# Up and gate products of the feed-forward as plain fp32 matmuls

### What does this kernel compute?

```python
def swiglu(h, w1, w3, w2):
    return (jax.nn.silu(h @ w1) * (h @ w3)) @ w2
...
x = x + m                                        # m: the mixer's output
x = x + swiglu(rmsnorm(x, norm_ffn[l]), w1[l], w3[l], w2[l])
```

### What was edited?

The two float32r parts of the weights and of the input go, with the halves' sum. TensorE multiplies the landed fp32 weights by the fp32 input, 136 columns, one product for each pair; it waits for the landing and not for the split. A slot of F counts as consumed when TensorE has read it. GpSimd's scaling by the inverse root moves to VectorE, which reads PSUM directly and multiplies.

```diff
-        hx = at(RES, "hx", [P, KD, 2, N], F32R)
-        w_hi = [at(first, f"w_hi{s}", [P, 2048], F32R) ...
-        w_lo = [at(first + 2048, f"w_lo{s}", [P, 2048], F32R) ...
+        hx = at(RES, "hx", [P, KD, N])
...
 def consumed(u):
-            if kind == "F":
-                return wlo_done, i + 1
...
             # GpSimd
-            pool.wait_ge(rso_act, 2)
-            for q in range(FT // 2):
-                pool.wait_ge(sum_done, q + 1)
-                nc.gpsimd.tensor_tensor(uu[q % 2][:], uu[q % 2][:], rso[:].unsqueeze(1).broadcast_to([P, 4, N]),
-                                        ALU.mult).then_inc(uu_done, 1)
...
             # ScalarE: weight_hi(0) to weight_hi(21) go, and
-                nc.scalar.activation(tmp[q % 2][:], halves_of(q)[1], ACT.Copy).then_inc(tmp_act, 1)
...
             # VectorE: weight_lo(0) to weight_lo(21) and the lo part of hx go, and
+            dve.wait_ge(rso_act, 2)
             for q in range(FT // 2):
-                dve.wait_ge(tmp_act, q + 1)
+                dve.wait_ge(pe_own, OWN_AT[group_unit(f"H{q}")] + 1)
+                bank = GROUPS[G[f"H{q}"]][1]
...
-                nc.vector.tensor_tensor(uu[q % 2][:], halves_of(q)[0], tmp[q % 2][:], ALU.add).then_inc(sum_done, 1)
+                nc.vector.tensor_tensor(uu[q % 2][:], ps[:, bank:bank + 4, 0:N], rso[:].unsqueeze(1).broadcast_to([P, 4, N]),
+                                        ALU.mult).then_inc(sum_done, 1)
...
             # TensorE
-                        pe.wait_ge(wlo_done, 2 * q + e + 1)
-                        hi, lo = (x[(2 * q + e) % 3][:].rearrange("p (k n) -> p k n", k=KD) for x in (w_hi, w_lo))
+                        u = us[e]
+                        pe.wait_ge(*landed(u))
+                        w = by_k(u, KD)
...
-                                        pe.wait_ge(hlo_done, k // 2 + 1)
-                                    c = slice(P * t, P * (t + 1))
-                                    last = split_product(bank + 2 * e + t, hi[:, k, c], lo[:, k, c],
-                                                         hx[:, k].rearrange("p t n -> p (t n)"), k == 0, k == KD - 1)
+                                        pe.wait_ge(h_done, k // 2 + 1)
+                                    last = mm(ps[:, bank + 2 * e + t, 0:N], w[:, k, P * t:P * (t + 1)], hx[:, k],
+                                              start=k == 0, stop=k == KD - 1)
```

More of the change, by code:

```diff
@@ L270, in build @@
         t1 = at(RES + 8112, "t1", [P, KD, N])
-        hx = at(RES, "hx", [P, KD, 2, N], F32R)
-        w_hi = [at(first, f"w_hi{s}", [P, 2048], F32R) for s, first in enumerate((XH, XH + 4096, KT))]
-        w_lo = [at(first + 2048, f"w_lo{s}", [P, 2048], F32R) for s, first in enumerate((XH, XH + 4096, KT))]
-        tmp = [at(RES + 10832 + 544 * s, f"tmp{s}", [P, 4, N]) for s in range(2)]
+        hx = at(RES, "hx", [P, KD, N])
         uu = [at(RES + 9200 + 544 * s, f"uu{s}", [P, 4, N]) for s in range(2)]
@@ L315, in build @@
         x1_done, xg_done = sem("x1_done"), sem("xg_done")
-        silu_act, hid_done, uu_done = sem("silu_act"), sem("hid_done"), sem("uu_done")
-        whi_act, wlo_done, hlo_done = sem("whi_act"), sem("wlo_done"), sem("hlo_done")
-        tmp_act, sum_done = sem("tmp_act"), sem("sum_done")
+        silu_act, hid_done = sem("silu_act"), sem("hid_done")
+        sum_done = sem("sum_done")
         y_done = sem("y_done")
@@ L380, in consumed @@
             return pe_own, OWN_AT[u] + 1
-        def halves_of(q):
-            b = GROUPS[G[f"H{q}"]][1]
-            return ps[:, b:b + 4, 0:N], ps[:, b:b + 4, N:NN]
         def low_rank_read(i):
@@ L797, in _ @@
             gate(1)
[L799 to L804, removed]
             gate(2)
-            weight_hi(0)
             gate(3)
-            weight_hi(1)
             for p in range(4):
@@ L813, in _ @@
                 for k in (2 * p, 2 * p + 1):
-                    inst = nc.scalar.activation(hx[:, k, 0], x1[:, k], ACT.Copy, scale=pv[:, V_GFFN + k:V_GFFN + k + 1])
+                    inst = nc.scalar.activation(hx[:, k], x1[:, k], ACT.Copy, scale=pv[:, V_GFFN + k:V_GFFN + k + 1])
                     if k % 2 == 0:
@@ L818, in _ @@
                         inst.then_inc(h_done, 1)
-            weight_hi(2)
-            weight_hi(3)
             act.wait_ge(pe_sso, 1)
@@ L824, in silu @@
             def silu(q):
-                act.wait_ge(uu_done, q + 1)
+                act.wait_ge(sum_done, q + 1)
                 if q >= 2:
@@ L831, in _ @@
             for q in range(FT // 2):
[L832 to L836, removed]
-                nc.scalar.activation(tmp[q % 2][:], halves_of(q)[1], ACT.Copy).then_inc(tmp_act, 1)
[L838 to L842, removed]
+                silu(q)
             act.preload_act_table_set(EXP_LN)
@@ L1163, in _ @@
             settle()
[L1164 to L1169, removed]
             gated(0)
@@ L1173, in _ @@
             gated(2)
-            weight_lo(0)
             take("G3", ga[:, 6:8])
             gated(3)
-            dve.wait_ge(pe_own, OWN_AT[U["G", 2]] + 1)
-            weight_lo(1)
             def residual(p):
@@ L1183, in residual @@
                 nc.vector.tensor_tensor(x1[:, c], group_ps(f"O{p}"), xo[:, c], ALU.add).then_inc(x1_done, 1)
-            residual(0)
             for p in range(4):
[L1187 to L1197, removed]
+                residual(p)
             def hidden(q):
@@ L1201, in hidden @@
                 nc.vector.tensor_tensor(hid[:, 2 * q:2 * q + 2], sl[q % 2][:], uu[q % 2][:, 1::2], ALU.mult).then_inc(hid_done, 1)
-            weight_lo(2)
+            dve.wait_ge(rso_act, 2)
             for q in range(FT // 2):
-                if q < FT // 2 - 1:
-                    weight_lo(2 * q + 3)
-                dve.wait_ge(tmp_act, q + 1)
+                dve.wait_ge(pe_own, OWN_AT[group_unit(f"H{q}")] + 1)
+                bank = GROUPS[G[f"H{q}"]][1]
                 if q >= 2:
                     dve.wait_ge(hid_done, q - 1)
-                nc.vector.tensor_tensor(uu[q % 2][:], halves_of(q)[0], tmp[q % 2][:], ALU.add).then_inc(sum_done, 1)
-                if q < FT // 2 - 2:
-                    weight_lo(2 * q + 4)
+                nc.vector.tensor_tensor(uu[q % 2][:], ps[:, bank:bank + 4, 0:N], rso[:].unsqueeze(1).broadcast_to([P, 4, N]),
+                                        ALU.mult).then_inc(sum_done, 1)
                 if q:
@@ L1271, in group_free @@
                         pe.wait_ge(grp, f + 1)
-            def split_product(bank, hi, lo, h, first, last):
-                mm(ps[:, bank, 0:NN], hi, h, start=first, stop=False)
-                return mm(ps[:, bank, 0:N], lo, h[:, 0:N], start=False, stop=last)
             def own_unit(name, u, acts, between=None):
```

### What did one profiled run look like?

How to read it: one execution, slowest core, us unless ns; L and a number is a source line. 1 busy time by engine, 2 the same in 40 slices (tenths; PEclk the granted TensorE clock), 3 DMA queues, 4 the chain that set the end, 5 groups by cost and what they waited for, 6 DMA issues and landing times.

```text
span 379.0 us, 7020 instructions; the slowest of 8 cores (375.8 to 379.0 us)
## 1 busy us (share of the span) xinstructions
PE 370.9 (98%) x3040; PEld 351.5 (93%) x3040; DVE 186.5 (49%) x278; ACT 168.9 (45%) x258; POOL 53.5 (14%) x69
## 2 busy tenths in 40 slices
PE   8999999999999999999999999999999999999994
PEld 7899989889999988888888989999999999999994
DVE  0676777695737312124101124689787878311113
ACT  1785899884754031211200145357765666120000
POOL 0000000002109940000000030051211121110010
PEclk9999999999999999999998999999999999999998
DMA  7979634300687505323102699769999997639201
GB/s 187 317 258 259 243 107 173 105 7 0 227 271 261 202 3 210 110 104 105 57 16 97 195 310 330 316 179 331 328 332 358 343 323 260 202 112 304 85 2 59
DMA packets 12432, 72.84 MB, mean 192 GB/s; under 512 B 1520, under 2 KB 1904, under 8 KB 5360
## 3 DMA queue, kind: packets, MB, share of 16 engines
q1 hardware_dynamic: 12096, 71.53, 56.2%
q0 software_dynamic: 160, 0.79, 0.5%
q10 hardware_dynamic: 144, 0.07, 0.1%
HBM read 71.03 MB, written 1.34 MB: 191 GB/s over the span
## 4 chain that ended last, share of the span: by engine, by line
PE 95%; DVE 3%; issue 1%; DVEq 0%; ACT 0%; POOL 0%; POOLq 0%
PE ps L1275 16%; PE ps L1249 12%; PE ps L1250 11%; PE ps L1285 11%; PE ps L1251 11%; PE ps L1640 11%; PE ps L1276 6%; PE ps L1595 3%; PE ps L1336 3%; PE ps L1481 2%; PE ps L1485 1%; PE ps L1330 1%; PE ps L1303 1%; DVE kb L1055 1%; DVE hx L1192 1%
## 5 line engine op out<-in xcount | busy, mean ns | idle before, releaser
L1275 PE MATMUL ps<-hx,w_hi 128*128 128x272 f32 x352 | 83.8, 336 | 0.2 <-DVE hx L1192 0.2
L1276 PE MATMUL ps<-hx,w_lo 128*128 128x136 f32 x352 | 79.6, 226 | 0.0
L1276 PEld LDWEIGHTS ps<-hx,w_lo 128*128 128x128 f32 x352 | 67.2, 191 | 0.0
L1275 PEld LDWEIGHTS ps<-hx,w_hi 128*128 128x128 f32 x352 | 66.3, 188 | 0.4 <-DVE hx L1192 0.4
L1168 DVE TENSOR_TENSOR w_lo<-raw,w_hi 128x2048 fp32r<-128x2048 f32 x22 | 53.5, 2435 | 17.9 <-ACT w_hi L804 17.9
L804 ACT ACTIVATE w_hi<-raw 128x2048 fp32r<-128x2048 f32 x22 | 42.0, 1911 | 14.2 <-PE ps L1276 10.7
L1249 PE MATMUL ps<-x_hi,res_hi 128*128 128x256 f32 x144 | 41.9, 291 | 0.5 <-DVE x_lo L867 0.5
L1285 PE MATMUL ps<-hl,raw 128*128 128x136 f32 x352 | 42.0, 280 | 0.0
L1285 PEld LDWEIGHTS ps<-hl,raw 128*128 128x128 f32 x352 | 41.2, 190 | 0.2 <-issue 0.2
L1640 PE MATMUL ps<-hid,raw 128*128 128x136 f32 x352 | 41.0, 279 | 0.0
L1640 PEld LDWEIGHTS ps<-hid,raw 128*128 128x128 f32 x352 | 40.8, 190 | 0.0
(11 more groups left out here) (258 smaller groups left out, 570.1 us busy)
## 6 DMA issues: line engine op xcount, KB each, us to landing
raw<-in_F SPq DMA_DIRECT2D x22, 1024.0 KB, 12.8
raw<-in_D SPq DMA_DIRECT2D x8, 1024.0 KB, 5.8
raw<-in_R SPq DMA_DIRECT2D x4, 1024.0 KB, 11.7
raw<-in_V SPq DMA_DIRECT2D x4, 1024.0 KB, 5.8
raw<-in_S SPq DMA_DIRECT2D x8, 512.0 KB, 4.3
raw<-in_G SPq DMA_DIRECT2D x4, 1024.0 KB, 6.5
raw<-in_O SPq DMA_DIRECT2D x4, 1024.0 KB, 14.2
raw<-in_T SPq DMA_DIRECT2D x8, 448.0 KB, 4.5
```

What stands on the lines that cost most here:

```text
L1275: mm(ps[:, bank, 0:NN], hi, h, start=first, stop=False)
L1276: return mm(ps[:, bank, 0:N], lo, h[:, 0:N], start=False, stop=last)
```

### How long did it take before?

| what | value |
|---|---|
| time, median of 3 runs | 380.84 us (380.67 to 380.84) |
| the profiled execution's own time | 380.78 us |
| its span on the slowest core | 379.0 us (cores: 375.8 to 379.0) |
| PE busy | 370.9 us, 98% |
| DVE / ACT / POOL busy | 186.5 / 168.9 / 53.5 us |
| chain that ended last: PE's share | 95% |
| HBM read | 71.03 MB |

### What was predicted before the run?

The prediction took TensorE to bound the kernel: 353 plain products in 82.2 us instead of 84.03 us save 1.8 us, the removed work nothing more, so 380.84 - 1.8 gives 379.0 us, range 378.2 to 380.0.

### Faster or slower?

Run time went down by 0.62%.

| what | before | after |
|---|---|---|
| time, median of 4 runs each | 380.84 us (380.67 to 380.9) | 378.63 us (378.58 to 378.93) |
| ratio after / before, 95% interval | | 0.9938 (0.9926 to 0.995) |
| the profiled execution's own time, its span | 380.78, 379.0 us | 378.93, 377.1 us |
| DVE, ACT, POOL busy | 186.5, 168.9, 53.5 us | 128.7, 122.5, 38.2 us |
| PE busy | 370.9 us | 368.0 us |

The kernel is 0.6% faster, by 2.2 us. VectorE lost 58 us of work, ScalarE 46 us, GpSimd 15 us; TensorE, the engine that sets the time, lost 2.9 us.

The account below looks back on a forecast made before the run.

Parts of the forecast that it names:

- TensorE bounds the stage: Up and gate stage: TensorE's groups follow each other, with only 0.22 us idle, so only its products' cost counts.
- the removed work is worth nothing beyond that wait of 0.22 us: Splits, halves' sum and GpSimd's scaling: TensorE waited for none longer than 0.22 us, so dropping them gives nothing more.
- a plain product is not half of a pair, but 233 ns: Up and gate stage: a plain fp32 product over 136 columns is two records, 233 ns as in gate units, output, down.
- The term that was mis-sized: Up and gate stage: 353 plain products at 233 ns take 82.2 us instead of 84.03 us, gaining 1.8 us.
- the stated range: Whole kernel's time: between 378.2 and 380.0 us, around a forecast of 379.0 us.
- TensorE would not wait for weights: Up and gate stage: units read at 281 GB/s, transfers made 309 GB/s, seven slots give a lead; no wait expected.
- The feared way to a slower kernel: After about 254 us, remaining 27 MB arrive at only 191 GB/s, taking 143 us; kernel about 407 us; slower 0.03.

### Why was the prediction right, and which term was mis-sized?

The main cause of the measured outcome: the kernel's time in the up and gate stage is TensorE's time for its products, and one plain fp32 product over 136 columns costs 231.7 ns where the pair of float32r products that it replaces cost 236.8 ns. Over the 320 products of groups H1 to H10 that is 1.65 us. Group H0, the first 32, gave 0.60 us more: 0.16 us by the same difference, 0.22 us as a wait for the input's lo part that is gone, and the rest around that wait and at the group's ends. Together 2.25 us less in the stage, and 2.2 us in the time. With the pairs put back alone, and nearly all splitting left out, the stage took 84.05 us again and the kernel 381.87 us; with the plain products kept and all 22 splits put back as idle work, the stage took 81.78 us and the kernel 378.72 us, the same as the change.

- That TensorE bounds the stage, and that the removed work is worth nothing beyond that wait of 0.22 us: right. ScalarE and VectorE lost about 104 us of busy time between them, and putting the weight splits back cost nothing.
- That a plain product is not half of a pair, but 233 ns: right in kind. The prediction read this from plain products of the same shape elsewhere in the kernel, and did not say why. The experiments do. A plain product stands in the profile as two records, two matmuls with a load of 128 x 128 weights each. Each record takes 115.8 ns and is held by its 136 columns: with weights of half the width it still took 116.1 ns. With 68 columns instead it took 111.6 ns; that is a floor, the load of its weights, for with the weights halved as well it fell to at most 60.5 ns. A pair is two records as well. With both of them over 136 columns of float32r a record took 111.7 ns, the floor again. So the lo one costs the load, and the hi one over 272 columns is left with about 236.8 - 111.6 = 125.2 ns. The starts of the weight loads in the kernel before fit: 0.12 to 0.13 us from a lo load to the next hi load, 0.11 us from a hi load to the next lo load.

```profile
330.15 0.19 PEld L1276 LDWEIGHTS ps<-hx,w_lo 128*128 128x128 f32 x1
...
330.27 0.19 PEld L1275 LDWEIGHTS ps<-hx,w_hi 128*128 128x128 f32 x1
...
330.38 0.19 PEld L1276 LDWEIGHTS ps<-hx,w_lo 128*128 128x128 f32 x1
...
330.51 0.19 PEld L1275 LDWEIGHTS ps<-hx,w_hi 128*128 128x128 f32 x1
```

Both forms load 128 x 128 weights twice, and that alone is 223 ns of either. The columns that the change saves were mostly streamed behind loads, and those that stay are dearer: 136 columns of plain fp32 hold a record for 116 ns, 272 of float32r for about 125 ns.

- The term that was mis-sized: a plain product was put at 233 ns, a stage of 82.2 us and 1.8 us gained; it measured 231.7 ns, 81.78 us and 2.25 us. The 233 ns came from groups divided by their count with their ends in them: 40.98 us for the down product includes the drain of its last record, and the distances from one group to the next include the seams between groups. A difference of 1.3 ns is small beside 233 and large beside the 236.8 - 233 = 3.8 ns that were left of a pair as the gain. The time, 378.63 us, lies inside the stated range all the same.
- That TensorE would not wait for weights, although a slot now stays taken until TensorE has read it: right. It read a unit in 16 x 231.7 ns = 3.71 us, 283 GB/s, and the profile has no wait of TensorE for a landing in the stage. The prediction compared the reading with the rate of the transfers, and they made 295 GB/s; but a unit is now fetched only when a slot is let go, so that this rate is no measure of the reserve. The lead is: the last unit of the stage was issued at 304.4 us, TensorE began on it at 330.14 - 3.71 = 326.4 us, 22 us later, and a unit lands 8.0 us after its issue (median). With half the weight columns and half the input columns, a product of at most 121 ns and some 540 GB/s to read, TensorE waited for landings, 14.6 us in all, while the transfers ran at 336 GB/s. The feared way to a slower kernel, in which the remaining transfers come only at the span's mean rate of 191 GB/s, did not come. (Its terms, a first slot free at 254 us and 143 us for what is still to come, add up to 397 us; what makes it 407 us is not worked out there.)

The Trainium skill, in "FP8 and Floating Point Precision", section "TensorE Precision Notes", says that true fp32 is made of four passes through the array. An estimate by that page, if a pass takes one column per cycle at 2.4 GHz, is 4 x 136 / 2.4 = 227 ns; this trace has 231.7 ns, about 2% more, and agrees.

The Trainium skill, in "TensorE: Matmul & The Clock Gate", section "LDWEIGHTS (loading the stationary operand)", puts a load at its number of columns divided by 1.2, in ns; an estimate by it is 107 ns for 128 columns. The measured floor of 111.6 ns a record is about 5% above that, and with 64 columns it fell to at most 60.5 ns, as the page has it.

### What carries over to other kernels?

Where a matmul streams few columns, count the loads of its weights first: two matmuls with 128 x 128 weights took 223 ns here, over 68 columns of plain fp32 each as over 136 of float32r. Price a product by the distance between starts deep inside a long group, not by a group's length over its count, above all where the gain is the small difference of two large costs. Work on other engines that only prepares operands ahead of time costs nothing while TensorE never waits for it: the 22 splits, put back, left the kernel at 378.72 us. Removing such work makes a simpler kernel, not a faster one.

### What did the runs show of the hardware that was not expected?

- In these runs a record costs about the longer of load and stream: 111.6 ns with 128 x 128 weights over 68 columns of plain fp32, 111.7 ns over 136 columns of float32r, 116.1 ns with 128 x 64 weights and 115.8 ns with 128 x 128 weights over 136 columns of plain fp32, at most 60.5 ns with 128 x 64 weights over 68.
- At 136 columns plain fp32 is thus almost balanced: stream and load differ by 4 ns. Weights of half the width alone gave nothing, and half the columns alone gave 4%.
